# The modulation vector moves from TensorE to GpSimd, and the feed-forward changeovers are woven differently

## The chip, the cores and the metric

One core of a Trainium2 chip runs the whole program. The metric is device microseconds (us) of one execution, the median of several runs. The engines are named as in the profile: PE is TensorE, PEld its weight load, DVE VectorE, ACT ScalarE, POOL GpSimd, SP SyncE, which here only issues transfers. The profile page and the trace come from one profiled execution.

## The reference, cut to what matters

Two transformer layers of a first block run over 256 tokens of width 1024, and then one layer of a second block. Everything is float32. Each layer of the first block has two feed-forward parts around a mixer:

```python
x = x + 0.5 * swiglu(rmsnorm(x, g_ffn1[l]), w_ffn1_gate[l], w_ffn1_up[l], w_ffn1_down[l])
u = rmsnorm(x, g_mix[l])          # mixer: projections, three branches, gates, output
...
x = x + merged @ w_out[l]
x = x + 0.5 * swiglu(rmsnorm(x, g_ffn2[l]), w_ffn2_gate[l], w_ffn2_up[l], w_ffn2_down[l])
```

The second block is modulated by a vector c, which does not depend on x:

```python
c_act = jax.nn.silu(c)
mod = (c_act @ w_ada[l] + b_ada[l])[:, None, :]       # 1024 -> 6144
shift1, scale1, gate1, shift2, scale2, gate2 = jnp.split(mod, 6, axis=-1)
h = _rmsnorm(x, norm1_w[l]) * (1.0 + scale1) + shift1
x = x + gate1 * _mixer(h, ...)
h = _rmsnorm(x, norm2_w[l]) * (1.0 + scale2) + shift2
x = x + gate2 * _moe(h, ...)
```

The 32 experts of the second block (`_moe`) are all computed. The product `c_act @ w_ada`, 1024 by 6144, is what the change moves.

## The kernel before

Activations lie transposed, 1024 features as eight chunks of 128 partitions, 256 tokens along the free axis. Weights come from memory in tiles of 1.5 MB (128 x 3072) through a ring of four places that SP fills. A tile holds three **units** of 128 x 1024. Each unit is split in two on the chip: ACT rounds it to `u_hi` (`round_unit`, L576), DVE subtracts to get the rest `u_lo` (`low_unit`, L1096), and PE multiplies with both halves, so that a product of two float32 matrices is three products of rounded halves (L1873, L1876, L1877), or two where the rounded and the remaining half of the activations stand side by side in one 512-wide operand (L1901, L1904). There are four buffers of `u_hi` and `u_lo`; ACT may round unit k as soon as PE has begun unit k-3.

A layer is 207 units: 66 of the first feed-forward part (FFN1), 14 of queries and keys (QK), 16 of values, 37 of gates and branches, 8 of the output product (OUT), 66 of the second feed-forward part (FFN2). A feed-forward part has 22 tiles of 128 hidden features, and each takes three units: gate, up and down. For each, PE makes gate and up; ACT moves half of the gate result out of PSUM (L611), DVE adds the other half and scales it (L1172, L1178), ACT takes silu (L620), DVE scales (L1184), ACT moves half of up (L615), DVE adds (L1186), multiplies (L1188), rounds (L1190) and subtracts (L1192) to give `acts`, which `down` multiplies. PE's order is gate and up of tile i+1, then down of tile i.

At the end of a part the sum is added to x chunk by chunk: PE counts `down_done` for each of four PSUM banks, DVE adds a bank to x (L1234), ACT rounds it with the next gain (`round_x`, L597) and squares it, DVE makes the remainder (`low_x`, L1127) and counts `h_ready`, for which PE waits before the two chunks of that bank. This is called a changeover here.

The modulation is made by PE out of 16 further tiles of the ring. `ada_tile` (L1986) multiplies one such tile with the padded column vector `cpad`; DVE turns the result (L1144), `ada_sums` (L1994) adds quarters, DVE copies the result to `mod` (L1150). The 16 tiles stand in pairs at eight places (`ADA_PLACES`): at the changeover to QK, inside the first unit of OUT, at the changeover to FFN2 and at that to FFN1 of layer 1, and at the beginning of the second block. Which unit lies in which ring tile is set by `SECTIONS`. All order is written out by hand; engines meet through semaphores alone.

POOL does little: a few transfers, three multiplications late in the program.

## Time and profile before

| | |
|---|---|
| time, median of 3 runs | 2569.1 us (2567.81 to 2571.1) |
| span of the profiled execution, first to last instruction | 2566.8 us |
| PE busy | 2532.3 us, 99% of the span |
| DVE busy | 1562.2 us, 61% |
| ACT busy | 949.1 us, 37% |
| POOL busy | 14.4 us, 1% |
| granted TensorE clock, mean | 0.999 |

The profiled execution is one of its own, and the three runs are timed without a profile; the span lies 2.3 us under their median. Times inside the program are given in us from the span's start. Layer 0 runs to about 657 us, layer 1 to about 1306 us, the mixer of the second block to about 1620 us, and the experts to the end. A busy PE in this table means that some matmul was in flight.

### The profile page before, as it was taken

Reading aid. Unit: us, or ns where it says so; the run is one execution under the profiler, and the core shown is the slowest. Engines: PE = TensorE matmul, PEld = TensorE weight load, DVE = VectorE, ACT = ScalarE, POOL = GpSimd, SP = SyncE. Lnnn points to the kernel's source line nnn. Section 1 sums busy time; section 2 is a strip of 40 time slices with the busy share of each in tenths; the row PEclk is TensorE's granted clock in tenths of the full one; section 3 lists DMA queues with packets and bytes.
Section 4 is the critical chain, followed back from the end, with each engine's and each line's share of the span. In section 5 each row is a group of like instructions: output and inputs, shape, how many; then the busy total and the mean of one; then the engine's idle time right before and its main releaser. Section 6 shows DMA issues by size and latency. Waiting matters only on the chain.

```text
span 2566.8 us, 45389 instructions
## 1 busy us (share of the span) xinstructions
PE 2532.3 (99%) x18060; PEld 1989.4 (78%) x18061; DVE 1562.2 (61%) x2987; ACT 949.1 (37%) x1581; POOL 14.4 (1%) x15
## 2 busy tenths in 40 slices
PE   9999999999999999999999999999999999999998
PEld 7999799899899979989988899755555555555554
DVE  7776766777877766677786795544443434343434
ACT  5454554544544455454454554311111111111111
POOL 0000000000000000000000000000000000000000
PEclk9999999999999999999999999999999999999999
DMA  9655245654554534565554236999999999999997
GB/s 292 245 189 215 108 153 189 255 188 179 222 186 182 221 111 172 197 255 188 184 188 169 103 144 222 376 426 428 428 429 429 428 429 429 428 429 429 429 428 295
DMA packets 70937, 705.82 MB, mean 275 GB/s; under 512 B 11175, under 2 KB 11431, under 8 KB 14311
## 3 DMA queue, kind: packets, MB, share of 16 engines
q1 hardware_dynamic: 65736, 695.69, 67.6%
q0 software_dynamic: 5056, 7.99, 1.3%
q8 instruction: 116, 1.90, 0.3%
q14 instruction: 29, 0.24, 0.0%
HBM read 699.95 MB, written 3.67 MB: 274 GB/s over the span
## 4 chain that ended last, share of the span: by engine, by line
PE 87%; DMA 5%; DVE 5%; ACT 2%; issue 1%; SPq 0%; DVEq 0%; ACTq 0%
PE ps L2484 15%; PE ps L1901 12%; PE ps L1873 10%; PE ps L1876 10%; PE ps L1877 10%; PE ps L2508 8%; PE ps L1904 6%; DMA slot<-in_experts 4%; PE ps L2459 4%; PE ps L2521 2%; PE ps L2494 1%; PE ps L1917 1%; PE ps L1921 1%; PE ps L1920 1%; DVE u_lo L1096 1%
## 5 line engine op out<-in xcount | busy, mean ns | idle before, releaser
L1096 DVE TENSOR_TENSOR u_lo<-ring,u_hi 128x1024 fp32r<-128x1024 f32 x500 | 609.1, 1224 | 279.7 <-ACT u_hi L576 272.6
L576 ACT ACTIVATE u_hi<-ring 128x1024 fp32r<-128x1024 f32 x498 | 523.4, 1055 | 361.1 <-PE ps L1873 185.1
L1901 PE MATMUL ps<-hs,u_hi 128*128 128x512 f32 x1408 | 502.7, 399 | 1.3 <-DVE hs L1127 1.3
L2484 PE MATMUL ps<-slot,xg 128*64 128x256 f32 x4096 | 465.6, 379 | 2.9 <-DMA slot<-in_experts 2.9
L2484 PEld LDWEIGHTS ps<-slot,xg 128*64 128x64 f32 x4096 | 293.3, 137 | 207.0 <-issue 63.3
L1904 PE MATMUL ps<-hs,u_lo 128*128 128x256 f32 x1408 | 395.3, 281 | 0.0
L1901 PEld LDWEIGHTS ps<-hs,u_hi 128*128 128x128 f32 x1408 | 264.7, 188 | 66.4 <-DVE hs L1127 2.8
L1873 PE MATMUL ps<-hs,u_hi 128*128 128x256 f32 x1000 | 287.8, 288 | 1.7 <-DVE hs L1127 1.2
L1876 PE MATMUL ps<-hs,u_hi 128*128 128x256 f32 x1000 | 282.9, 283 | 0.0
L1877 PE MATMUL ps<-hs,u_lo 128*128 128x256 f32 x1000 | 282.8, 283 | 0.0
L1904 PEld LDWEIGHTS ps<-hs,u_lo 128*128 128x128 f32 x1408 | 266.1, 189 | 0.1
L2508 PE MATMUL ps<-slot,eact 128*64 128x512 f32 x1020 | 246.8, 605 | 0.4 <-DVE eact L1766 0.4
L1728 DVE SCALAR_TENSOR_TENSOR y_tok<-ps,wt,y_tok 128x512 f32<-128x512 f32 x128 | 90.1, 746 | 188.4 <-PE ps L2521 188.4
L1873 PEld LDWEIGHTS ps<-hs,u_hi 128*128 128x128 f32 x1000 | 191.6, 192 | 10.6 <-ACT mqk L847 4.2
L1873 PE MATMUL ps<-acts,u_hi 128*128 128x256 f32 x704 | 199.3, 283 | 0.3 <-DVE acts L1192 0.3
L1876 PE MATMUL ps<-acts,u_hi 128*128 128x256 f32 x704 | 199.3, 283 | 0.0
L1877 PE MATMUL ps<-acts,u_lo 128*128 128x256 f32 x704 | 199.2, 283 | 0.0
L1022 ACT ACTIVATE hid_tok<-ps 128x256 f32<-128x256 f32 x128 | 49.2, 384 | 389.1 <-PE ps L2484 389.1
L1876 PEld LDWEIGHTS ps<-hs,u_hi 128*128 128x128 f32 x1000 | 191.8, 192 | 0.3
L1877 PEld LDWEIGHTS ps<-hs,u_lo 128*128 128x128 f32 x1000 | 191.7, 192 | 0.0
L1026 ACT ACTIVATE sig<-glu 128x128 f32<-128x128 f32 x128 | 39.6, 309 | 281.9 <-DVE glu L1759 281.9
L1873 PEld LDWEIGHTS ps<-acts,u_hi 128*128 128x128 f32 x704 | 133.7, 190 | 4.6 <-DVE acts L1192 0.6
(395 smaller groups left out, 3540.0 us busy)
## 6 DMA issues: line engine op xcount, KB each, us to landing
slot<-in_experts SPq DMA_DIRECT2D x251, 1536.0 KB, 24.9
ring<-in_stream SPq DMA_DIRECT2D x183, 1536.0 KB, 6.4
slot<-in_experts SPq DMA_DIRECT2D x5, 1024.0 KB, 6.1
bias<-bias_rows POOLq DMA_DIRECT2D x2, 1280.0 KB, 11.4
konst<-in_konst POOLq DMA_DIRECT2D x1, 2272.0 KB, 11.2
slot<-in_experts SPq DMA_DIRECT2D x4, 512.0 KB, 29.2
bias_rows<-vecs POOLq DMA_DIRECT2D x3, 512.0 KB, 12.0
x_tok<-in_x SPq DMA_DIRECT2D x1, 1024.0 KB, 4.9
```

Of the source, the lines that this page charges most:

```text
L576: nc.scalar.activation(u_hi[buffer_of(l, k)][:, :], raw_unit(l, k), ACT.Copy).then_inc(unit_hi, 1)
L1096: nc.vector.tensor_tensor(u_lo[b][:, :], raw, u_hi[b][:, :].bitcast(F32), ALU.subtract).then_inc(unit_lo, 1)
L1728: nc.vector.scalar_tensor_tensor(out=ys, in0=ps[:, banks[half], :], scalar=wt[:, t, 0, bass.ds(e, 1)], in1=ys, op0=ALU.mult, op1=ALU.add). ...
L1873: mm = mm_(dst, hi, x_hi, start=first, stop=False, skip_group_check=True)
L1876: mm_(dst, hi, x_lo, start=False, stop=False, skip_group_check=True)
L1877: return mm_(dst, lo, x_hi, start=False, stop=last, skip_group_check=True)
L1901: mm = mm_(ps[:, bank, :], hi[:, b], src[:, c, :, :], start=c == 0, stop=False, skip_group_check=True)
L1904: mm = mm_(ps[:, bank, 0:TOK], lo[:, b], src[:, c, 0, :], start=False, stop=c == DC - 1, skip_group_check=True)
L2459: mm = mm_(ps[:, bank, c * CAP:(c + 1) * CAP], h_tok[:, t, c * P:(c + 1) * P], place[:, t, 0:CAP], start=t == 0, stop=t == TT - 1)
L2484: mm = mm_(ps[h * CAP:(h + 1) * CAP, j % 2, 0:2 * P], xg[:, r % 2, k * PAIRS + c, :], w[:, at:at + 2 * P], start=k == 0 and c == 0, stop=k ...
L2508: mm = mm_(ps[h * CAP:(h + 1) * CAP, 4, :], eact[:, j % 2, k, :], w[:, h * 512:h * 512 + 512], start=j == 0 and k == 0, stop=j == PAIRS - ...
L2521: mm_(ps[:, banks[h], :], placeT[rows, b, t * P:(t + 1) * P], outd[rows, :], start=True, stop=True).then_inc(scat_ready, 1)
```

## The change

The matrix `w_ada` is stored transposed, three columns of the result in each of 128 partitions of a tile, 16 tiles as before. POOL loads them on its own queue into two places of their own, `ada_w`, and c into `c_rows`, spread over all partitions. ACT applies silu to `c_rows` in FFN2 of layer 0. POOL multiplies each tile with `c_rows` in six pieces of 512 and then adds halves onto halves until one number is left of each 1024, with a wait on its own semaphore after each level. It begins when OUT of layer 0 has ended (`out_ready`). The buffers lie where layer 1's attention has its own, so ACT and DVE wait in layer 1 for `ada_done`, DVE ahead of the first `scores` and ACT ahead of `take_proj`. PE's `ada_tile` and `ada_sums`, DVE's `turn_ada` and `take_ada` and the 16 ring tiles go.

PE's order in a feed-forward part becomes gate and up of tile i+2, then down of tile i. The last two downs (`last_downs`) are interleaved by bank, so that the first bank is complete earlier. After a changeover PE takes the two chunks of a bank in the first two units before it waits for the next bank (`project_two`, `gate_and_up`), where it went through one unit and then the next. ACT and DVE split one more unit ahead at these places.

```diff
+            pool.wait_ge(out_ready, OUTS)
+            pool.dma_start(c_rows[:, :], c_in.to_broadcast([P, D])).then_inc(c_landed, 16)
+            load_ada(0)
+            load_ada(1)
+            pool.wait_ge(c_ready, 1)
+            halves = (512, 256, 128, 64, 32, 16, 8, 4, 2)
...
+            for n in range(ADA_TILES):
...
+                    for part in (slice(0, D // 2), slice(D // 2, D)):
+                        pool.tensor_tensor(ada_terms[:, col, part], ada_w[n % 2][:, col, part], c_rows[:, part], ALU.mult).then_inc(ada_step, 1)
+                s += 2 * ADA_COLS
+                pool.wait_ge(ada_step, s)
+                if n + 2 < ADA_TILES:
+                    load_ada(n + 2)
+                for h in halves:
+                    for cs in ([slice(col, col + 1) for col in range(ADA_COLS)] if h > 128 else [slice(0, ADA_COLS)]):
+                        pool.tensor_tensor(ada_terms[:, cs, 0:h], ada_terms[:, cs, 0:h], ada_terms[:, cs, h:2 * h], ALU.add).then_inc(ada_step, 1)
+                        s += 1
+                    pool.wait_ge(ada_step, s)
...
+                        if l > 0:
+                            v.wait_ge(ada_done, ADA_TILES)
                         scores(0)
...
+            def gate_and_up(l, k, h_count):
+
+                first, second = unit(l, k), unit(l, k + 1)
+                for b in range(OUTS):
+                    pe.wait_ge(h_ready, h_count + b)
+                    for i, (hi, lo) in enumerate((first, second)):
+                        for c in (2 * b, 2 * b + 1):
...
+                def last_downs(i, k):
+
+                    pe.wait_ge(act_ready, f_count(l, f, i))
+                    down_bank(i, k, 0, begin=True)
+                    down_bank(i, k, 1)
+                    pe.wait_ge(act_ready, f_count(l, f, i + 1))
+                    for b in range(OUTS):
+                        down_bank(i + 1, k + 1, b, last=True, begin=b == 2).then_inc(down_done, 1)
+                        if b < 2:
+                            down_bank(i, k, b + 2)
...
-                        up_gate(2 + s, k0 + 5 + 3 * s, g)
-                        down(1 + s, k0 + 7 + 3 * s, g)
-                down(FF_TILES - 1, k0 + 65, last=True)
-
-            def ada_tile(n, bank):
...
+                        up_gate(2 + s, k0 + 4 + 3 * s, g)
+                        down(s, k0 + 6 + 3 * s, g, first=isinstance(g, int) and s == 0)
+
+                four_tiles(0)
+                with pe.Fori(1, (FF_TILES - 2) // 4) as g:
+                    four_tiles(g)
+                last_downs(FF_TILES - 2, k0 + 64)
```

The first place is PE at the changeover from FFN1 to QK of layer 0. The names are out<-in; `acts` belongs to the last down, `ring,cpad` to the modulation, `hs` to the first unit of QK. Before, the order is:

```order
L1876 MATMUL ps<-acts,u_hi_65 128x256
L1877 MATMUL ps<-acts,u_lo_69 128x256
L1986 MATMUL ps<-ring,cpad 32x384 [waits tile_landed3,cpad_ready]
L1986 MATMUL ps<-ring,cpad 32x384 x7
L1986 MATMUL ps<-ring,cpad 32x384 [waits tile_landed0]
L1986 MATMUL ps<-ring,cpad 32x384 x7
L1873 MATMUL ps<-hs,u_hi_66 128x256 [waits h_ready,unit_lo]
L1876 MATMUL ps<-hs,u_hi_66 128x256
```

In the changed kernel the same place reads (u_hi_65 is the first unit of QK here, u_hi_66 the second):

```order
L1852 MATMUL ps<-acts,u_lo_68 128x256
L1848 MATMUL ps<-hs,u_hi_65 128x256 [waits h_ready,unit_lo]
L1851 MATMUL ps<-hs,u_hi_65 128x256
L1852 MATMUL ps<-hs,u_lo_69 128x256
L1848 MATMUL ps<-hs,u_hi_65 128x256
L1851 MATMUL ps<-hs,u_hi_65 128x256
L1852 MATMUL ps<-hs,u_lo_69 128x256
L1848 MATMUL ps<-hs,u_hi_66 128x256
L1851 MATMUL ps<-hs,u_hi_66 128x256
L1852 MATMUL ps<-hs,u_lo_70 128x256
```

The 16 modulation matmuls are gone from between the last down and the first unit of QK, and the second unit follows after two chunks of the first.

The second place is POOL, which had no instruction here before; these are the first of 16 such tiles, from the end of OUT of layer 0 on.

```order
L535 DMA c_rows<-in_c 128x1024 [waits out_ready]
L532 DMA ada_w_99<-in_ada 128x3072
L532 DMA ada_w_100<-in_ada 128x3072
L546 ISA
L546 TENSOR_TENSOR ada_terms<-ada_w_99,c_rows 128x512 [waits ada_landed0,c_ready]
L546 TENSOR_TENSOR ada_terms<-ada_w_99,c_rows 128x512 x5
L532 DMA ada_w_99<-in_ada 128x3072 [waits ada_step]
L553 TENSOR_TENSOR ada_terms<-ada_terms 128x512 x3
L553 TENSOR_TENSOR ada_terms<-ada_terms 128x256 [waits ada_step]
L553 TENSOR_TENSOR ada_terms<-ada_terms 128x256 x2
L553 TENSOR_TENSOR ada_terms<-ada_terms 128x3x128 [waits ada_step]
L553 TENSOR_TENSOR ada_terms<-ada_terms 128x3x64 [waits ada_step]
```

So POOL gets 20 additions and multiplications for each tile, 320 in all, and 17 transfers to issue, all new.

The third place is DVE in layer 1, at the first scores of the attention. Before:

```order
L1096 TENSOR_TENSOR u_lo_71<-ring,u_hi_67 128x1024 [waits unit_hi]
L1096 TENSOR_TENSOR u_lo_68<-ring,u_hi_64 128x1024 [waits unit_hi]
L1310 SCALAR_TENSOR_TENSOR S_93<-ps,bias 128x768 [waits logits_ready,bias_landed]
L1315 TENSOR_REDUCE small<-S_93 128x1 [waits scores_made]
L1096 TENSOR_TENSOR u_lo_69<-ring,u_hi_65 128x1024 [waits unit_hi]
```

In the changed kernel:

```order
L1100 TENSOR_TENSOR u_lo_70<-ring,u_hi_66 128x1024 [waits unit_hi]
L1100 TENSOR_TENSOR u_lo_67<-ring,u_hi_63 128x1024 [waits unit_hi]
L1290 SCALAR_TENSOR_TENSOR S_92<-ps,bias 128x768 [waits logits_ready,ada_done,bias_landed]
L1295 TENSOR_REDUCE small<-S_92 128x1 [waits scores_made]
L1100 TENSOR_TENSOR u_lo_68<-ring,u_hi_64 128x1024 [waits unit_hi]
```

The scores of layer 1 now also wait until POOL has made all of `mod`, and the splitting of weight units stands behind them on DVE.

## Rows read from the trace of the kernel before

**Rows 1.** The page's first section: busy time, share of the span, instructions.

```profile
span 2566.8 us, 45389 instructions
PE 2532.3 (99%) x18060; PEld 1989.4 (78%) x18061; DVE 1562.2 (61%) x2987; ACT 949.1 (37%) x1581; POOL 14.4 (1%) x15
```

**Rows 2.** PE in order of time, first changeover to QK: start, length, instructions, [idle before].

```profile
199.45 0.28 PE L1873 MATMUL ps<-acts,u_hi 128*128 128x256 f32 x1
...
205.29 2.79 PE L1986 MATMUL ps<-ring,cpad 128*32 128x384 f32 x32
...
210.25 0.39 PE L1873 MATMUL ps<-hs,u_hi 128*128 128x256 f32 x1 [0.42 <-DVE hs L1127]
...
211.43 0.38 PE L1873 MATMUL ps<-hs,u_hi 128*128 128x256 f32 x1 [0.20 <-DVE hs L1127]
...
221.39 0.25 PE L1994 MATMUL ps<-adaT,quarters 128*32 128x6 f32 x8
```

**Rows 3.** DVE in order of time, last tile of FFN1, layer 0.

```profile
201.31 0.42 DVE L1192 TENSOR_TENSOR acts<-gu,acts 128x256 fp32r<-128x256 f32 x1
```

**Rows 4.** PE in order of time at other places of the modulation pairs.

```profile
443.73 2.79 PE L1986 MATMUL ps<-ring,cpad 128*32 128x384 f32 x32
...
472.58 0.49 PE L1901 MATMUL ps<-hs,u_hi 128*128 128x512 f32 x1 [0.33 <-DVE hs L1127]
...
663.93 0.50 PE L1901 MATMUL ps<-hs,u_hi 128*128 128x512 f32 x1 [0.42 <-DVE hs L1127]
...
1314.00 0.47 PE L1917 MATMUL ps<-u_hi,hs 128*128 128x512 f32 x1 [1.31 <-DVE hs L1459]
```

**Rows 5.** DVE in order of time, inside OUT of layer 0.

```profile
445.02 0.43 DVE L1401 TENSOR_TENSOR ms<-mraw,ms 128x256 fp32r<-128x256 f32 x1 [0.48 <-ACT ms L809]
```

**Rows 6.** DVE in order of time, two successive tiles of FFN2, layer 0.

```profile
563.74 1.23 DVE L1096 TENSOR_TENSOR u_lo<-ring,u_hi 128x1024 fp32r<-128x1024 f32 x1 [0.98 <-ACT u_hi L576]
...
572.26 1.23 DVE L1096 TENSOR_TENSOR u_lo<-ring,u_hi 128x1024 fp32r<-128x1024 f32 x1 [0.97 <-ACT u_hi L576]
```

**Rows 7.** DVE groups from 487 to 904 us: busy us, mean ns, idle us before.

```profile
L1096 DVE TENSOR_TENSOR u_lo<-ring,u_hi 128x1024 fp32r<-128x1024 f32 x144 | 175.8, 1223 | 53.9 <-ACT u_hi L576 50.5 <-ACT u_hi L585 0.9
...
L1178 DVE TENSOR_TENSOR gu<-gu,rstd 128x256 f32<-128x256 f32 x42 | 17.8, 425 | 1.4
...
L1186 DVE TENSOR_TENSOR gu<-ps,gu 128x256 f32<-128x256 f32 x42 | 17.8, 424 | 11.9 <-ACT gu L615 11.9
L1172 DVE TENSOR_TENSOR gu<-ps,gu 128x256 f32<-128x256 f32 x42 | 17.8, 423 | 26.1 <-ACT gu L611 26.1
...
L1190 DVE CAST acts<-gu 128x256 fp32r<-128x256 f32 x42 | 12.3, 294 | 1.4
```

**Rows 8.** ACT in order of time, the beginning of FFN2, layer 0.

```profile
484.72 0.36 ACT L615 ACTIVATE gu<-ps 128x256 f32<-128x256 f32 x1
```

**Rows 9.** POOL groups, shapes apart.

```profile
L560 POOL TENSOR_TENSOR konst<-konst,gate_rows 128x1024 f32<-128x1024 f32 x1 | 2.4, 2367 | 27.8 <-DVE xg L1746 27.8
...
L2795 POOL MEMSET const-uint8-127<- 128x1 uint8 x1 | 0.1, 102 | 0.0
```

**Rows 10.** POOL in order of time, its three late multiplications.

```profile
1607.10 1.90 POOL L554 TENSOR_TENSOR diag<-konst,mod 128x1024 f32<-128x1024 f32 x1 [647.71 <-PE ps L1877]
1636.81 2.37 POOL L560 TENSOR_TENSOR konst<-konst,gate_rows 128x1024 f32<-128x1024 f32 x1 [27.82 <-DVE xg L1746]
2558.11 2.35 POOL L564 TENSOR_TENSOR y_normed<-y_tok,norm_rows 128x1024 f32<-128x1024 f32 x1 [918.94 <-DVE y_tok L1728]
```

**Rows 11.** DVE in order of time, beside those three.

```profile
1608.25 1.82 DVE L1096 TENSOR_TENSOR u_lo<-ring,u_hi 128x1024 fp32r<-128x1024 f32 x1 [1.65 <-ACT u_hi L576]
...
1636.82 2.38 DVE L1803 TENSOR_SCALAR flagf<-konst,fullest 128x3 f32<-128x3 f32 x1
...
2558.52 0.74 DVE L1728 SCALAR_TENSOR_TENSOR y_tok<-ps,wt,y_tok 128x512 f32<-128x512 f32 x1
```

**Rows 12.** Tile S in layer 1: length in ns, and when its first instruction started.

```profile
L1310 DVE SCALAR_TENSOR_TENSOR S<-ps,bias x1: 951/951/951, 904.2 to 904.2; 128x768 f32<-128x768 f32 x1
```

More of the change, by code:

```diff
@@ L756, in _ @@
                 a.wait_ge(rtok_taken, l + 1)
+                if l > 0:
+                    a.wait_ge(ada_done, ADA_TILES)
                 for r in range(4):
@@ L1199, in ffn @@
                 if l > 0 or f > 0:
-                    for i in range(2):
-                        turn_ada((6 if f == 0 else 4 + 8 * l) + i, 2 + i)
-                if f == 1:
                     low_unit(l, k0 + 2)
+                    low_unit(l, k0 + 3)
                 gate_of(0)
-                if l == LAYERS - 1 and f == 1:
-                    take_ada(2, 6)
                 if l == 0 and f == 0:
@@ L1420, in _ @@
                 low_merged(DC - 1)
-                for i in range(2):
-                    turn_ada(8 * l + 2 + i, i)
                 def add(b):
@@ L1905, in project_wide, with project_two @@
                 return mm
+            def project_two(l, k, bank, h_count):
+                first, second = unit(l, k), unit(l, k + 1)
[3 more added lines that the diff above has]
+                        for c in (2 * b, 2 * b + 1):
+                            cs = slice(c * P, (c + 1) * P)
+                            mm = products(ps[:, bank, i * TOK:(i + 1) * TOK], hi[:, cs], lo[:, cs], hs[:, c, 0, :], hs[:, c, 1, :], i == c == 0, c == DC - 1,
+                                          begin=c == (0 if i == 0 else DC - 2))
+                return mm
+            def gate_and_up(l, k, h_count):
+                first, second = unit(l, k), unit(l, k + 1)
+                for b in range(OUTS):
+                    pe.wait_ge(h_ready, h_count + b)
+                    for i, (hi, lo) in enumerate((first, second)):
+                        for c in (2 * b, 2 * b + 1):
+                            cs = slice(c * P, (c + 1) * P)
+                            mm = mm_(ps[:, i, :], hi[:, cs], hs[:, c, :, :], start=c == 0, stop=False, skip_group_check=True)
+                            if c == (0 if i == 0 else DC - 2):
+                                mm.then_inc(unit_started, 1)
+                            mm = mm_(ps[:, i, 0:TOK], lo[:, cs], hs[:, c, 0, :], start=False, stop=c == DC - 1, skip_group_check=True)
+                        if b == OUTS - 1:
+                            mm.then_inc((gate_ready, up_ready)[i], 1)
             def project_tok(l, k, c, banks, widths, last, h_count=None):
@@ L1936, in up_gate, with down_bank @@
                     project_wide(l, k + 1, bank + 1, hs, g).then_inc(up_ready, 1)
-                def down(i, k, g=0, first=False, last=False):
+                def down_bank(i, k, b, g=0, first=False, last=False, begin=False):
                     a = (i - 1) % 4
-                    pe.wait_ge(act_ready, f_count(l, f, i, g))
-                    hi, lo = unit(l, k, g)
-                    for m in range(DC):
-                        b = slice(m * P, (m + 1) * P)
-                        mm = products(ps[:, DOWN + m // 2, m % 2 * TOK:(m % 2 + 1) * TOK], hi[:, b], lo[:, b], acts[:, a, 0, :], acts[:, a, 1, :],
-                                      first and m % 2 == 0, last, begin=m == 0)
-                        if last and m % 2:
-                            mm.then_inc(down_done, 1)
@@ L1949, in ffn @@
-                first_ada = None if l == 0 and f == 0 else 6 if f == 0 else 4 + 8 * l
-                if first_ada is not None:
-                    for i in range(2):
-                        ada_tile(first_ada + i, 2 + i)
-                    pe.wait_ge(ada_row, first_ada)
-                up_gate(0, k0)
+                    hi, lo = unit(l, k, g)
+                    for m in (2 * b, 2 * b + 1):
+                        cs = slice(m * P, (m + 1) * P)
+                        mm = products(ps[:, DOWN + b, m % 2 * TOK:(m % 2 + 1) * TOK], hi[:, cs], lo[:, cs], acts[:, a, 0, :], acts[:, a, 1, :],
+                                      first and m % 2 == 0, last, begin=begin and m % 2 == 0)
@@ L2726, in lay_out @@
         assert len(units) == LU
-        tiles = np.empty((STARTS[l + 1] - STARTS[l], P, TILE), np.float32)
-        edges = [k for k, _ in SECTIONS[l]] + [LU]
-        for (k, t), end in zip(SECTIONS[l], edges[1:]):
-            tiles[t:t + (end - k) // TILE_UNITS] = tiles_of(units[k:end])
-        for n, (at, t) in enumerate(ADA_PLACES):
-            if at == l:
-                tiles[t] = ada[n]
-        parts.append(tiles)
+        parts.append(tiles_of(units))
     w_in = i["w_in_2"][0]
@@ L2746, in lay_out @@
     assert len(units) == SU
-    t = tiles_of(units)
-    parts += [t[:1], ada[14:], t[1:]]
+    parts.append(tiles_of(units))
     w_exp = i["w_exp_in_2"][0]
```

203 lines of the change are left out of this document (66 added, 137 removed).

## Prediction

> **What bounds the kernel now.** I read the page first: PE is busy for 2532.3 of 2566.8 us, and every other engine far less [rows 1]. So anything that leaves PE's stream shortens the time, and anything that makes PE wait lengthens it. Then I read the order of time on PE at the places of the change. A modulation pair takes 2.79 us of PE's stream [rows 2], and there are eight pairs. Each pair fills a time in which PE would otherwise wait for new activations; behind it PE still waits 0.42 and 0.20 us at the changeover to QK [rows 2]. Last I read DVE, which feeds PE: in the steady feed-forward part a tile repeats after 572.26 - 563.74 = 8.52 us [rows 6], and DVE works there three splittings of 1.223 us, six operations of about 0.425 (three of the six groups are shown) and one of 0.294, 6.5 us together [rows 7]. It idles some 2.0 us in each tile: the idle times ahead of the splitting and of the two PSUM additions, 53.9, 26.1 and 11.9 us over 42 tiles and the QK units behind them [rows 7]. This idle time is the cover for whatever slows DVE.
>
> **What PE gives back.** A tile of 8.52 us is 72 slots of 256 columns (16 chunks of 512 and 256 columns, and 24 products), so a slot is 0.118 us and a chunk of gate or up 0.355 us.
> QK, two changeovers: the pair and the two waits go, as the interleaved bank order leaves 1.42 us of work between one `h_ready` and the next: 2.79 + 0.42 + 0.20 = 3.41 each, 6.8 us.
> OUT, two pairs: the last merged chunk is ready at 445.45 [rows 5], and the pair begins at 443.73 [rows 4]. Without it PE waits 1.72 us, so 1.07 each is won, 2.1 us.
> FFN2, two changeovers: the last bank is not ready before 472.58 [rows 4], pair or no pair. Before, two gate chunks and eight of up come after it, and now four chunks in all: 6 x 0.355 = 2.1 each, 4.2 us.
> FFN1 of layer 1, one: 2.79 and the 0.42 us wait [rows 4], 3.2 us.
> The pair at the second block fills a wait for DVE that goes on for 1.31 us after it [rows 4]: nothing.
> The four groups of `ada_sums`, 0.25 us each [rows 2]: 1.0 us.
> Against these stands `last_downs`. The last up has left PE at 199.45 [rows 2] and its `acts` are ready at 201.31 + 0.42 = 201.73 [rows 3], 2.28 us later. Now only two banks, 12 slots or 1.42 us, lie in between, so PE waits some 0.86 us at the end of each of four parts: 3.4 us lost.
> Sum: 6.8 + 2.1 + 4.2 + 3.2 + 1.0 - 3.4 = 14 us won.
> The later down costs PE nothing in the steady part: the same products stand in another order, and the waits for `acts` there are already hidden behind other units. The transfers are the same 16 tiles on another queue; each has more than 14 us (the arithmetic of one tile, below) to land. DVE loses 16 transposes and is not the worse for it.
>
> **What POOL costs.** A tile of the transposed matrix is 3072 multiplications and 3069 additions per partition. POOL's nearest row takes 2367 ns for 1024 elements [rows 9], 2.31 ns each, so a tile takes 14.2 us and all sixteen 227 us. With a fixed cost of 0.1 us as in POOL's smallest row [rows 9] for each of 320 instructions it is 259 us. Nine pieces per tile have 512 elements (1.18 us), three 256 (0.59), eight are smaller. POOL may begin once ACT has made silu of c behind its move at 484.72 [rows 8], and must be done when layer 1's first scores start, at 904.2 [rows 12]: 419 us. By itself it would fit.
>
> It is not by itself. POOL's multiplication of 1607.10 ends at 1609.00 [rows 10]; a splitting that begins at 1608.25 takes 1.82 us instead of 1.23 [rows 11] and ends as if it had started 0.15 us before POOL's recorded end. The one-input `flagf`, three numbers wide, begins at 1636.82 beside POOL's 2.37 us and takes 2.38 us [rows 10, 11]. But the addition out of PSUM at 2558.52, in the middle of POOL's third instruction, has its usual length, 0.74 us [rows 10, 11]. I read this as one port that a POOL instruction holds to its end, and that DVE needs when two tensors come from SBUF or when it handles two numbers at a time. The Trainium skill says so too (GPSIMD Engine Reference, section 8, Key points: the interfaces are shared, with contention for two-port modes and for two SBUF inputs), and speaks against the change. Its page Advanced Engine Details and Errata (VectorE Performance Modes, Mode Summary) names two-port instructions alone; by that the splitting would not be held, only the 0.294 us cast once in a tile, and the time would be that of the first rival. The splitting of 1.82 us is against it.
>
> In a feed-forward tile eight DVE instructions need the port: three splittings, four operations of two SBUF tensors, one cast: 3 x 1.223 + 4 x 0.425 + 0.294 = 5.66 us. Beside that, DVE has 2.0 us idle and 0.85 us on PSUM additions, 2.9 us that POOL may have free.
> *Every one waits.* If the two take turns, each of the eight waits for a piece. The twelve long pieces meet 1.5 tiles and hold DVE for 9 x (1.18 - 0.15) + 3 x (0.59 - 0.15) = 10.6 us, of which 1.5 x 2.9 = 4.3 are covered: 6.3 us over, 16 times: 100 us. POOL is then done in about 16 x 2.5 = 40 feed-forward tiles, just in time.
> *Every second waits.* Then twelve long pieces spread over three tiles: 10.6 - 8.7 = 1.9 us over, 16 times: 30 us. But POOL is behind: three tiles of 8.5 us and 1.9 for the long pieces alone make 16 x 27.5 = 440 us against 419 + 30, and the eight small pieces and the waits between them come on top, at 3 us or so per tile 48. DVE then stands at the scores for some 40 us: 70 us in all.
> *From the other side.* Two sizes of DVE rows, 425 ns for 256 and 1223 for 1024 [rows 7], give 1.04 ns per element and 0.16 us fixed. If DVE holds the port for the elements alone, its demand over the window is 204 us (without the fixed part) instead of 175.8 + 4 x 17.8 + 12.3 = 259. POOL less 0.15 us per instruction is 179. Together 383 us, which fits into 419: no stall. With whole lengths it is 259 + 227 = 486, or 518 with the fixed costs: 67 to 99 us too much.
> PE has a reserve of some 7 us, which is spent once: a unit may be rounded three units (8.5 us) before it is used, and splitting it takes 1.2. I take 65 us, a little under the lower of the two ways of taking turns, since the gaps between POOL's dependent additions give DVE free turns.
> By the Trainium skill alone (GPSIMD Engine Reference, section 3.1, 4497 ns for 2048 elements), POOL's work would be an estimated 288 us, and the port sum about 548.
>
> **Sum.** From the profiled span, 2566.8 - 14 + 65 = 2617.8 us. The runs' median stands 2.3 us over this span, and I add that: 2620 us, 2.0% slower. DVE is late first; behind it the units, so PE waits for `u_lo` throughout FFN2 of layer 0 and FFN1 of layer 1.
>
> **The rivals.** *The port fits (faster).* The demand is 383 us as above, POOL slips into DVE's idle time, and only the 14 us count: 2555 us. For it: only two instructions of DVE were seen to be held, each once, by pieces of 1024 elements, and no row shows how long DVE keeps POOL out. Against it: 91% of a port with turns to take leaves little room, and DVE's chain in a tile (6.5 of 8.52 us) allows 2.0 us. It decides from a stall below 14 us.
> *POOL starves (slower).* DVE takes the port whenever it has work and POOL gets only what is free: 42 x 2.9 = 122 us, and some 20 in QK. About 85 us of work are left at 904.2, and DVE, with the splittings queued behind its scores, waits for them (ACT's own wait, ahead of the value projections, comes later and is covered by this one): 2569 - 14 + 85 = 2640 us. PE would be full in the feed-forward parts and stand still at the values of layer 1.
> *The two cancel.* A stall of 10 to 20 us leaves 2564 to 2574 us; nothing but a chance meeting of sizes speaks for it.
>
> **How the numbers follow.** Turn-taking with a stall of 35 to 105 us: 0.50, from 2590 to 2660 us. Starving: 0.12. More than all of this, as when the fixed costs are larger: 0.03. Cancelling: 0.10. Fitting: 0.25. About 0.2% (5 us) is what a measurement tells from no change, so faster 0.25, same 0.10, slower 0.65. The likeliest gives 2620 us. The range leaves out a part of the fitting case below 2552 and the upper end of the slow ones above 2662.
>
> **What the profile would show.** Right: POOL busy from 487 us on, splittings beside it much longer than 1.23 us, PE idle before L1876 and L1848 for `u_lo` in FFN2 of layer 0 and FFN1 of layer 1 and nowhere else, tiles of 10 us and more there; some 2.5 us less (3.41 - 0.86) at the changeover to QK of layer 0, which comes before POOL begins. Wrong: splittings of 1.8 us but PE full (the port fits), or a long wait of DVE for `ada_done` (starving), or POOL's pieces much shorter than 1.18 us.

## The result and the profile after

The changed kernel takes 2659.0 us (median of four runs, 2656.6 to 2660.5), the kernel before in the same comparison 2570.1 us (four runs, 2567.8 to 2573.0). The ratio is 1.0345, with a 95% interval of 1.0332 to 1.0357: 3.4% slower. The profiled execution took 2659.8 us, its span is 2658.0 us.

The first section of the page of the changed kernel, which answers to [rows 1], and two rows of its fifth:

```profile
span 2658.0 us, 45069 instructions
PE 2547.6 (96%) x17772; PEld 2010.0 (76%) x17773; DVE 1720.7 (65%) x2966; ACT 943.7 (36%) x1581; POOL 400.3 (15%) x352
...
L1100 DVE TENSOR_TENSOR u_lo<-ring,u_hi 128x1024 fp32r<-128x1024 f32 x500 | 680.0, 1371 | 247.2 <-ACT u_hi L586 243.5
...
L1848 PE MATMUL ps<-acts,u_hi 128*128 128x256 f32 x704 | 212.5, 302 | 54.8 <-DVE u_lo L1100 49.7
```

The modulation's matmuls have left PE, and yet PE is idle for longer. The 500 splittings take 1371 ns on the average. Where that happens is seen in the windows of the changed kernel (length, busy time and number of instructions of PE, PEld, DVE, ACT and POOL, then the granted clock of PE, the DMA share and GB/s):

```profile
203.00:440.00 237.00, 234.25 (x1715) 217.96 (x1714) 156.95 (x229) 125.57 (x203) 0.00 (x0) 1.00 0.42 153
...
490.00:700.00 210.00, 179.80 (x1066) 161.73 (x1067) 207.34 (x192) 75.72 (x114) 200.87 (x173) 0.91 0.56 207
700.00:880.00 180.00, 142.20 (x818) 124.33 (x816) 177.03 (x164) 67.77 (x106) 172.53 (x152) 0.91 0.48 179
...
960.00:1200.00 240.00, 235.52 (x1728) 219.25 (x1727) 155.28 (x224) 122.82 (x198) 0.59 (x1) 1.00 0.44 163
```

Between 490 and 880 us, the second feed-forward part (FFN2) of layer 0 and the first (FFN1) of layer 1, DVE is busy 99% and 98% of the time, POOL 96%, and PE 86% and 79%. In the other two windows PE is busy for 98% or more. In the kernel before the first of the two stretches reads:

```profile
490.00:700.00 210.00, 209.05 (x1381) 188.32 (x1380) 162.57 (x261) 107.97 (x161) 0.00 (x0) 1.00 0.53 196
```

The loss lies in this one stage, and there the engine without idle time is DVE (5.6 us idle in 390), not PE. DVE's groups between 490 and 700 us (the rows of before are [rows 7]):

```profile
L1100 DVE TENSOR_TENSOR u_lo<-ring,u_hi 128x1024 fp32r<-128x1024 f32 x57 | 112.7, 2003 | 0.0
L1174 DVE TENSOR_TENSOR gu<-gu,rstd 128x256 f32<-128x256 f32 x19 | 21.9, 1150 | 0.0
L1180 DVE CAST acts<-gu 128x256 fp32r<-128x256 f32 x19 | 17.3, 913 | 0.6
L1182 DVE TENSOR_TENSOR acts<-gu,acts 128x256 fp32r<-128x256 f32 x19 | 16.0, 841 | 0.7
L1178 DVE TENSOR_TENSOR gu<-gu 128x256 f32<-128x256 f32 x19 | 15.9, 835 | 0.7
L1168 DVE TENSOR_TENSOR gu<-gu,rstd 128x256 f32<-128x256 f32 x20 | 15.6, 779 | 0.7
L1164 DVE TENSOR_TENSOR gu<-ps,gu 128x256 f32<-128x256 f32 x20 | 8.2, 411 | 0.0
```

This is the plainest reading of the case. Every 256-wide operation with two tensors in SBUF takes 1.8 to 2.7 times its 425 ns, the cast 913 instead of 294, the splitting 2003 instead of 1223. The addition with one tensor out of PSUM (L1164) takes 411 ns, no more than before. So what slows DVE lies on the SBUF side, where POOL works too. The Trainium skill (SBUF — State Buffer, section "SBUF: two separate sides") says that the pair of ports is a lock, held for a whole instruction by whichever engine starts first, while the other stands still; these rows agree with it.

The waiting is mutual. POOL's groups in the changed kernel (480 to 900 us):

```profile
L546 POOL TENSOR_TENSOR ada_terms<-ada_w,c_rows 128x512 f32<-128x512 f32 x96 | 159.3, 1691 | 17.2 <-ACT c_rows L663 16.0
L553 POOL TENSOR_TENSOR ada_terms<-ada_terms 128x512 f32<-128x512 f32 x48 | 72.7, 1541 | 0.5
L553 POOL TENSOR_TENSOR ada_terms<-ada_terms 128x256 f32<-128x256 f32 x48 | 55.6, 1184 | 1.3
```

The shortest of the 96 multiplications took 1281 ns, the mean is 1691: some 0.4 us of each, on the average, is read here as waiting for DVE. Behind DVE stands PE, which waits for split units (total us, times, longest us; 480 to 960 us):

```profile
PE ps L1848 <- DVE u_lo L1100: 49.7, 21, 6.2
PE ps L1876 <- DVE u_lo L1100: 8.9, 5, 3.1
```

### The profile page after: what moved, and what is told of

It reads as the page before. It is cut to its first block, busy times and chain, and to the rows that moved or that the text cites. A ratio compares the mean times of both kernels' runs of the same rounds, so it can differ in the third digit from the quotient of the medians.

```text
span 2658.0 us, 45069 instructions
## 1 busy us (share of the span) xinstructions
PE 2547.6 (96%) x17772; PEld 2010.0 (76%) x17773; DVE 1720.7 (65%) x2966; ACT 943.7 (36%) x1581; POOL 400.3 (15%) x352
## 4 chain that ended last, share of the span: by engine, by line
PE 73%; DVE 15%; issue 5%; DMA 5%; ACT 2%; DVEq 0%; SPq 0%; ACTq 0%
PE ps L2451 15%; PE ps L1848 8%; PE ps L1851 8%; PE ps L1852 8%; PE ps L2475 8%; PE ps L1876 7%; DVE u_lo L1100 6%; DMA slot<-in_experts 4%; PE ps L2426 4%; PE ps L1879 4%; PE ps L2488 2%; DVE gu L1174 1%; PE ps L2461 1%; DVE acts L1180 1%; PE ps L1919 1%
## 5 line engine op out<-in xcount | busy, mean ns | idle before, releaser
L1100 DVE TENSOR_TENSOR u_lo<-ring,u_hi 128x1024 fp32r<-128x1024 f32 x500 | 680.0, 1371 | 247.2 <-ACT u_hi L586 243.5
L1876 PE MATMUL ps<-hs,u_hi 128*128 128x512 f32 x1360 | 489.6, 403 | 9.1 <-DVE u_lo L1100 8.9
L1879 PE MATMUL ps<-hs,u_lo 128*128 128x256 f32 x1360 | 384.2, 283 | 0.0
L1852 PE MATMUL ps<-hs,u_lo 128*128 128x256 f32 x1000 | 283.5, 284 | 0.0
L1848 PE MATMUL ps<-acts,u_hi 128*128 128x256 f32 x704 | 212.5, 302 | 54.8 <-DVE u_lo L1100 49.7
L1879 PEld LDWEIGHTS ps<-hs,u_lo 128*128 128x128 f32 x1360 | 260.0, 191 | 0.1
L553 POOL TENSOR_TENSOR ada_terms<-ada_terms 128x512 f32<-128x512 f32 (+8 forms) x208 | 211.7, 1030 | 10.5
L1851 PE MATMUL ps<-acts,u_hi 128*128 128x256 f32 x704 | 209.6, 298 | 0.0
L1852 PE MATMUL ps<-acts,u_lo 128*128 128x256 f32 x704 | 209.2, 297 | 0.0
L1848 PEld LDWEIGHTS ps<-acts,u_hi 128*128 128x128 f32 x704 | 144.6, 205 | 65.0 <-DVE u_lo L1100 41.8
L1852 PEld LDWEIGHTS ps<-hs,u_lo 128*128 128x128 f32 x1000 | 192.0, 192 | 0.0
## 6 DMA issues: line engine op xcount, KB each, us to landing
konst<-in_konst POOLq DMA_DIRECT2D x1, 2272.0 KB, 10.9
```

The source lines that it names most:

```text
L553: pool.tensor_tensor(ada_terms[:, cs, 0:h], ada_terms[:, cs, 0:h], ada_terms[:, cs, h:2 * h], ALU.add).then_inc(ada_step, 1)
L1100: nc.vector.tensor_tensor(u_lo[b][:, :], raw_unit(l, k), u_hi[b][:, :].bitcast(F32), ALU.subtract).then_inc(unit_lo, 1)
L1848: mm = mm_(dst, hi, x_hi, start=first, stop=False, skip_group_check=True)
L1851: mm_(dst, hi, x_lo, start=False, stop=False, skip_group_check=True)
L1852: return mm_(dst, lo, x_hi, start=False, stop=last, skip_group_check=True)
L1876: mm = mm_(ps[:, bank, :], hi[:, b], src[:, c, :, :], start=c == 0, stop=False, skip_group_check=True)
```

## The experiments

Three theories were to be told apart. **The port:** DVE and POOL take turns, DVE becomes the bound, and the loss is set by how the turns fall. **The clock:** PE's granted clock of 0.91 in that stage is a cause of its own; in the changed kernel the trace records 14 stretches at the lower level (1.2 GHz) there, 75.1 us together, so they can have cost 38 us at most. **The weave:** the new order of the units or the modulation's transfers cost time themselves. "The arithmetic" below is POOL's multiplications and additions.

**Without the arithmetic.**

```diff
-    for col in range(ADA_COLS):
-        for part in (slice(0, D // 2), slice(D // 2, D)):
-            pool.tensor_tensor(ada_terms[:, col, part], ada_w[n % 2][:, col, part], c_rows[:, part], ALU.mult).then_inc(ada_step, 1)
...
+    pool.tensor_tensor(mod[:, n * ADA_COLS:(n + 1) * ADA_COLS].unsqueeze(2), ada_w[n % 2][:, :, 0:1],
+                       c_rows[:, 0:ADA_COLS].unsqueeze(2), ALU.mult).then_inc(ada_done, 1)
```

> The changed kernel without GpSimd's multiplications and additions but for one of three elements per modulation tile; the modulation is wrong, its tiles are still loaded. Theory of the held port: all of the loss is GpSimd's arithmetic, so this shows what the rest of the change is worth: 2570 less the 14 us that TensorE gives back, 2555 us (2550 to 2560), and between 490 and 900 us a granted clock of 1.00 and u_lo groups of 1223 ns again. Rival, the new weave of units or the modulation's transfers cost the time: no faster than before, 2570 or more.

Measured: 2549.6 us (2549.2 to 2554.1), ratio to before 0.9924 (0.9907 to 0.994). The weave theory falls: the rest of the change wins 20.0 us, 6 more than forecast, and the arithmetic costs 2659.0 - 2549.6 = 109.4 us. The clock is granted in full, and splittings take what they did before (490 to 880 us):

```profile
L1089 DVE TENSOR_TENSOR u_lo<-ring,u_hi 128x1024 fp32r<-128x1024 f32 x138 | 168.5, 1223 | 47.4 <-ACT u_hi L575 45.0
```

**Shorter and longer pieces.**

```diff
-    for part in (slice(0, D // 2), slice(D // 2, D)):
+    for part in [slice(at, at + 256) for at in range(0, D, 256)]:
...
+    for part in (slice(0, D),):
```

The first line is the changed kernel's, with 20 instructions per tile (the expectations call them 22, a miscount). The second makes short pieces, 29 per tile, with the long additions cut likewise (one addition of 3 x 128 elements per tile stays whole); the third long ones, 13 per tile, with each addition over all three columns.

> GpSimd's instructions of at most 256 elements, 29 per tile in place of 22; the same elements. Two forms of the port theory. By total occupancy (VectorE loses in proportion to GpSimd's busy time, whatever the length of a piece): the same as the changed kernel or a little more for the added starts, 2655 to 2670 us. By turns (one GpSimd instruction for one of VectorE's): some 9.3 GpSimd instructions per feed-forward tile as now, so 464 instructions last 50 feed-forward tiles where 42 are there, each tile near 10.6 us, and the scores wait for the rest: 2650 to 2700 us, with a wait at the scores of layer 1.

Measured: 2617.8 us (2617.1 to 2620.1), ratio 1.0185 (1.0168 to 1.0202).

> GpSimd's instructions as long as they can be (1024 elements for a product, three columns at once in the additions), 13 per tile in place of 22; the same elements. By total occupancy: 2645 to 2660 us. By turns (each VectorE instruction with two operands in SBUF waits for a whole GpSimd instruction): 208 instructions, done after about 22 feed-forward tiles of some 16 us, so about 165 us lost in place of 100: 2700 us or more, and a tail of feed-forward tiles of 8.5 us before the scores.

Measured: 2704.6 us (2698.0 to 2705.7), ratio 1.0514 (1.0496 to 1.0532). POOL does the same additions and multiplications in all three, and the loss against 2549.6 us is 68, 109 and 155 us, in the order of the pieces' length. "By total occupancy" is out: the long pieces should have cost no more than the others. Turn-taking is right for the long pieces. For the short ones it came near in the pace (9.3 instructions per tile expected, 10.3 measured) and was wrong about the time: tiles are shorter than expected (9.6 instead of 10.6 us), and POOL is done at 955.9 us, before layer 1's first scores start at 957.7, so that no wait for it shows there. A window of the kernel with short pieces:

```profile
490.00:700.00 210.00, 186.08 (x1148) 168.00 (x1147) 206.88 (x217) 89.98 (x137) 202.29 (x214) 0.95 0.54 205
```

The same window of the kernel with long pieces:

```profile
490.00:700.00 210.00, 145.98 (x831) 127.54 (x832) 207.90 (x154) 58.78 (x90) 198.98 (x139) 0.87 0.50 187
```

The last count in brackets is POOL's: 214 and 139, and 173 in the changed kernel's window above, with 7, 10 and 9 DMA issues among them. Feed-forward tiles are counted by their additions out of PSUM and their casts in the same stretch: 20 and 20 with short pieces, 20 and 19 in the changed kernel, 16 and 15 with long ones. So POOL makes 207 / 20, 164 / 19.5 and 129 / 15.5 operations per tile: 10.3, 8.4 and 8.3. DVE has eight instructions in a tile that need the port. So it is about one for one (a little more of POOL's where its pieces are short), and the length of a piece sets the length of a tile (the time between two casts is 9.6, 10.9 and 13.6 us, averaged from 495 to 650 us).

This gives a balance, which the prediction drew for the twelve long pieces of a modulation tile alone. In each tile in which POOL works, some of its time lies in DVE's free time and costs nothing; all the rest is lost. Short pieces need more turns, so they spread over more tiles and use more free time. The shortest multiplications of 256, 512 and 1024 elements took 728, 1281 and 2364 ns, or 2.13 ns per element and 0.18 us fixed. POOL's own time is estimated from that.

| kernel | own time, us | instructions | tiles at the pace above | lost, us | free per tile, us |
|---|---|---|---|---|---|
| short pieces | 294 | 464 | 45 | 68 | (294 - 68) / 45 = 5.0 |
| changed kernel | 268 | 320 | 38 | 109 | 4.2 |
| long pieces | 247 | 208 | 25 | 155 | 3.7 |

The column on the right is worked out from the loss, not measured, so the table alone proves nothing; the two kernels with products alone, below, test it. The prediction had 2.9 us.

**Filling PE's waits.**

```diff
+    def fill(n):
+        for j in range(n):
+            mm_(ps[:, DOWN + j % OUTS, :], zeros[:, :], hs[:, j, :, :], start=False, stop=False, skip_group_check=True)
...
     for s in range(4):
+        if filled:
+            fill(6)
         up_gate(2 + s, k0 + 4 + 3 * s, g)
```

> Six more 512-wide matmuls by a tile of zeros ahead of each feed-forward tile but the first and last few, in the second feed-forward part of layer 0 and the first of layer 1; they add zero. They fill TensorE's waits, so that the granted clock there comes nearer to 1.00 than 0.91. If the stage is bound by VectorE at the port, the time stays: 2655 to 2665 us. If the stretches at 1.2 GHz themselves cost what the rows suggest at most (38 us), the time falls to 2620 to 2640 us.

Measured: 2665.5 us (2664.7 to 2669.6), ratio 1.0374 (1.0356 to 1.0391). PE's longest group of waits in this kernel (480 to 960 us):

```profile
PE ps L1850 <- DVE u_lo L1101: 26.8, 11, 5.5
```

And the window:

```profile
490.00:700.00 210.00, 193.56 (x1156) 173.32 (x1156) 205.43 (x191) 76.66 (x115) 201.11 (x172) 0.94 0.57 210
```

PE waits 27 instead of 50 us for `u_lo`, 51.2 us are left at the lower level in place of 75.1, and the time does not fall; it rises by 6 us, which was not taken apart (the added matmuls are work for PE too). The clock came only part of the way back, to 0.94 and 0.92, so this is not a run at full clock. But a third of the time at the lower level is gone and none of the 38 us came back. What rules the clock out as the bound is DVE: it is busy for 98% and 99% of the stage as before, and its 5.6 us of idle time in the changed kernel are about all that a faster PE could give back there. The lower clock fills time in which PE would have waited.

**The products alone, free and paced.** If the balance holds, the same work spread over more tiles must cost less. Both kernels multiply in pieces of 256 and leave out nearly all additions; the second has the lines marked +, where t counts feed-forward tiles from the third of FFN2 on, and goes on in FFN1 of layer 1.

```diff
     for part in [slice(at, at + 256) for at in range(0, D, 256)]:
+        if piece % 5 == 0:
+            t = piece // 5
+            pool.wait_ge(unit_lo, unit_count(0, FFN2 + 8 + 3 * t) if t < 20 else unit_count(1, FFN1 + 8 + 3 * (t - 20)))
         pool.tensor_tensor(ada_terms[:, col, part], ada_w[n % 2][:, col, part], c_rows[:, part], ALU.mult).then_inc(ada_step, 1)
```

> GpSimd makes the products alone, in pieces of 256, and nearly all additions are left out (the modulation is wrong): 12 products and one small addition per tile, 208 instructions, as fast as it gets on. By the theory of turns it gets on by some 9 instructions per feed-forward tile, so it works during 23 tiles; its own time is 192 x 0.6 to 0.7 = 115 to 130 us; of that 23 x 2.9 = 67 us lie in VectorE's free time, and 48 to 63 us are lost against the kernel without its arithmetic: 2597 to 2613 us. If the loss were in proportion to GpSimd's elements (half of them left: half of 109 us): 2604 us, which is the same here; the paced run tells them apart.

Measured: 2575.6 us (2573.5 to 2579.6), ratio 1.002 (1.0011 to 1.003), 26 us above the kernel without the arithmetic. The sign was right and the size half: 143 us of own time less 26, over 208 / 8.3 = 25 tiles (8.3 instructions per tile here too: 183 beside 22 tiles from 490 to 700 us), is 4.7 us of free time per tile, within the table's 3.7 to 5.0 and not the 2.9 us that the expectation used.

> The same products in the same pieces, but GpSimd waits after each five for the next feed-forward tile, so that its work spreads over 39 tiles in place of 23. By the theory of turns 5 x 0.65 = 3.2 us of GpSimd and 5.66 us of VectorE make 8.9 us in a tile of 8.52 at most, so nearly nothing is lost: 2550 to 2565 us. If a GpSimd instruction costs VectorE the same whenever it runs, the same as the free run, about 2600 us.

Measured: 2550.8 us (2549.8 to 2553.5), ratio 0.9927 (0.9911 to 0.9944). Nothing is lost. The window of the paced kernel:

```profile
490.00:700.00 210.00, 209.52 (x1377) 190.86 (x1377) 198.11 (x266) 108.96 (x164) 117.38 (x132) 1.00 0.66 250
```

POOL's products and DVE's casts in the same stretch:

```profile
L547 POOL TENSOR_TENSOR ada_terms<-ada_w,c_rows 128x256 f32<-128x256 f32 x114 | 108.7, 981 | 90.4 <-DVE u_lo L1096 89.8
...
L1176 DVE CAST acts<-gu 128x256 fp32r<-128x256 f32 x25 | 15.9, 634 | 0.9
```

Casts are still held (634 ns instead of 294) and products still wait (981 instead of 728), but PE is busy for 209.5 of 210 us. Five products per tile of 0.73 us are 3.6 us, just less than the smallest free time in the table. Being held costs nothing by itself; exceeding the free time does. The pace also fixes where in a tile POOL begins, behind a splitting; no run separates that from the number of pieces.

**The sums on VectorE.** A version meant to beat both kernels: DVE multiplies and sums a whole column in one instruction, one after most feed-forward tiles; POOL only loads, into three buffers.

```diff
+    def ada_sum(j):
+        n, col = j // ADA_COLS, j % ADA_COLS
+        ...
+        nc.vector.tensor_tensor_reduce(ada_w[n % 3][:, col, :], ada_w[n % 3][:, col, :], c_rows[:, :], 1.0, 0.0,
+                                       ALU.mult, ALU.add, mod[:, j:j + 1]).then_inc(ada_done, 1)
...
     low_unit(l, kg + 5, g)
...
+    for j in range((sums + 4 * g + s) * ADA // 40, (sums + 4 * g + s + 1) * ADA // 40):
+        ada_sum(j)
```

> The whole computation, with the modulation's columns made by VectorE: one instruction that multiplies a column of 1024 by c and sums it, after most feed-forward tiles of the second part of layer 0 and the first of layer 1, 48 in all; GpSimd only loads. Estimate of one: the 1.22 us of the splitting of the same 1024 elements. The theory that VectorE and GpSimd take turns, and that only what exceeds VectorE's free 2.9 us of a feed-forward tile costs anything: 48 x 1.22 = 59 us lie in 42 x 2.9 = 120 us that are free, so the time is that of the kernel without GpSimd's arithmetic, 2550 us (2548 to 2556), and it beats both kernels. Rival, order counts more than the sum: an instruction of 1.2 us at the end of a tile makes the next u_lo late by what exceeds the 0.98 us gap there, 0.25 to 0.5 us a tile: 2560 to 2570 us.

Measured: 2553.2 us (2551.6 to 2556.4), ratio to before 0.9931 (0.9914 to 0.9948): 0.7% faster than before and 106 us faster than the changed kernel. Its groups on DVE between 480 and 860 us:

```profile
L1082 DVE TENSOR_TENSOR u_lo<-ring,u_hi 128x1024 fp32r<-128x1024 f32 x133 | 162.2, 1221 | 2.5 <-ACT u_hi L568 0.6
L1142 DVE CUSTOM_DVE_ANT_0 ada_w<-ada_w,c_rows 128x1024 f32<-128x1024 f32 x48 | 57.9, 1219 | 0.0
```

The 57.9 us lie in DVE's idle time, which stood ahead of the splittings before [rows 7] and is nearly gone there (2.5 us left). PE waits for `u_lo` once between 470 and 900 us, for 0.4 us.

**Where the 20 us come from.** The kernel before, with one of the eight matmuls of each modulation tile:

```diff
-    for i in range(2):
-        for q in range(4):
-            mm = mm_(ps[32 * q:32 * q + 32, bank, 0:384], cpad[:, 2 * q + i, :], w[:, 2 * q + i, :], start=i == 0, stop=i == 1)
+    mm = mm_(ps[0:32, bank, 0:384], cpad[:, 0, :], w[:, 0, :], start=True, stop=True)
```

> The kernel before with one of the eight matmuls of each modulation tile (the modulation is wrong). It shows what TensorE's modulation matmuls alone cost in the kernel before: if they are all that the change gives back on TensorE, 16 tiles x 7/8 x 1.4 us = 19 us, 2551 us (2548 to 2555), as the changed kernel without GpSimd's arithmetic. If the sharing of chunks and the lag by two steps bring a part of it, 2556 us or more.

Measured: 2569.8 us (2566.9 to 2572.6), ratio 0.9995 (0.9985 to 1.0004): nothing is won, a plain miss. PE in order of time at the changeover of [rows 2], in this kernel:

```profile
204.99 1.48 PE L1984 MATMUL ps<-ring,cpad 128*32 128x384 f32 x4
207.25 0.36 PE L1873 MATMUL ps<-hs,u_hi 128*128 128x256 f32 x1 [0.79 <-DVE hs L1127]
...
208.55 0.39 PE L1873 MATMUL ps<-hs,u_hi 128*128 128x256 f32 x1 [0.35 <-DVE hs L1127]
...
209.95 0.39 PE L1873 MATMUL ps<-hs,u_hi 128*128 128x256 f32 x1 [0.42 <-DVE hs L1127]
```

The pair is 1.3 us shorter, and 0.79 and 0.35 us of new waits for `hs` take its place. From 205 to 1290 us PE waits 8.5 us for `hs` instead of 2.5, and from 1100 to 1130 us, where the second of the changeovers to FFN2 lies, the granted clock is 0.94 instead of 1.00. The matmuls filled a wait; taking them out wins nothing unless something else fills it. Three kernels with VectorE's sums undo what might: one ends the feed-forward parts in plain order (the upper half of the edit), one leaves the changeovers unshared (the lower half for QK, and the same for gate and up), one does both:

```diff
-    down_bank(i, k, 0, begin=True)
-    down_bank(i, k, 1)
+    down(i, k)
     pe.wait_ge(act_ready, f_count(l, f, i + 1))
...
-    project_two(l, QK0, 0, l * 12 + 5).then_inc(qk_ready, 1)
+    project(l, QK0, ps[:, 0, 0:TOK], hs, h_count=l * 12 + 5)
+    project(l, QK0 + 1, ps[:, 0, TOK:2 * TOK], hs).then_inc(qk_ready, 1)
```

> The kernel with VectorE's column sums (2553 us), and the last two output tiles of each feed-forward part in plain order: all four banks of the one, then all four of the other. What is left to explain is why taking the matmuls out of the kernel before won nothing and the changed kernel without GpSimd's arithmetic won 20 us. Theory: the changeovers wait for new activations, and the interleaved order of the last banks covers that wait; in plain order the last banks end 0.71 us apart in place of 1.42, and each of four changeovers loses 1.4 to 2.8 us: 2559 to 2565 us. Rival, the prediction's term: the interleaved end makes TensorE wait 0.86 us for the last activations, which plain order covers with 2.85 us of work: 2550 us.

Measured: 2556.5 us (2552.7 to 2557.3), ratio 0.995 (0.9933 to 0.9966).

> The kernel with VectorE's column sums, with the changeovers unshared: the first weight unit of a part takes all chunks before the second begins. Theory as above, that the sharing covers the waits for activations: the work of the second unit on the first three pairs of chunks (6 x 0.355 us) lies behind the last wait instead of before it, so up to 2.1 us at each of five changeovers: 2557 to 2564 us. Rival, the interleaved ends suffice by themselves: no change, 2551 to 2556 us.

Measured: 2564.9 us (2560.9 to 2567.1), ratio 0.9978 (0.9968 to 0.9987).

> Both undone. If these two are what the changeovers win, all of the 18 us against the kernel before is lost again but for what the matmuls cost beyond the waits that they filled: 2566 to 2572 us. If something else wins it (the stream with fewer tiles, the sums of the modulation on TensorE): well below that, 2553 to 2562 us.

Measured: 2563.0 us (2561.2 to 2569.0), ratio 0.9973 (0.9963 to 0.9983), between its two expectations.

Executions differ by some 3.6 us in their first 30 us (last section), which blurs steps of a few us. So the traces are compared from the end of the last `down` product of FFN1 in layer 0 to that of FFN2 in layer 1:

| kernel | first end, us | last end, us | between |
|---|---|---|---|
| before | 205.37 | 1305.79 | 1100.4 |
| before, one matmul per tile | 205.06 | 1305.11 | 1100.1 |
| changed, without the arithmetic | 205.08 | 1286.61 | 1081.5 |
| VectorE's sums | 208.67 | 1292.61 | 1083.9 |
| the same, plain ends | 205.14 | 1290.23 | 1085.1 |
| the same, unshared | 208.70 | 1302.86 | 1094.2 |
| the same, both undone | 205.04 | 1299.19 | 1094.2 |

The sharing of chunks at the changeovers is worth 10.2 us, the interleaved end some 1 us with it and nothing without it; from one trace of each kernel, 1 us can hardly be told from nothing. VectorE's sums cost 2.4 us. With both undone the kernel is still 6.3 us ahead of the kernel before; the rest of the pairs, their sums and transposes are gone there, and these 6.3 us were not taken apart further. In the unshared kernel PE waits at the changeover to FFN2 of layer 0 for what the sharing covered:

```profile
471.87 0.80 PE L1878 MATMUL ps<-hs,u_hi 128*128 128x512 f32 x1 [2.21 <-DVE hs L1113]
```

The waits are only some half of the 10.2 us: from 205 to 1290 us PE waits 9.6 us for `hs` in the unshared kernel and 3.7 us in the shared one. Behind this wait the clock falls to its lower level: the next chunks follow each other in 0.64 us instead of 0.35, for some 3 us. The windows of the unshared kernel around the two changeovers to FFN2:

```profile
460.00:490.00 30.00, 27.03 (x166) 24.13 (x165) 22.65 (x37) 18.27 (x28) 2.13 (x4) 0.94 0.82 321
1100.00:1130.00 30.00, 27.02 (x161) 24.16 (x160) 20.06 (x32) 16.88 (x27) 0.00 (x0) 0.89 0.33 113
```

With VectorE's sums and shared chunks both show a clock of 1.00. The missing 0.06 and 0.11 of 30 us are 5.1 us, an estimate of the clock's part. PE is the bound here, so here a lower clock costs time, as it did not in the stage that DVE bounds.

## Why the prediction was right, and where not

The forecast was 2620 us, and 2659.0 came. The sign and the mechanism held, DVE and POOL taking turns at one port; the size of the stall did not. That the time still lies in the 2590 to 2660 us forecast for turn-taking is luck in part: the measured stall is above the 35 to 105 us of that case, and PE's larger gain brings the time back under its end.

- *PE gives back 14 us:* 20.0 measured, in the kernel without the arithmetic. Of the terms, `last_downs` (3.4 us lost) did not appear: the last product of FFN1 in layer 0 ends at 205.08 us, 0.3 us before that of the kernel before, and PE waits for `acts` at the end of no part. That is more than half of the 6 us. "Only two banks lie in between" was the wrong step: since PE now makes gate and up two tiles ahead, the whole `down` of the third tile from the end also stands between the last up and the wait, 24 slots more, 36 or 4.3 us in all. In the kernel without the arithmetic the last up chunk and the end of its `acts` are these:

```profile
195.92 0.40 PE L1865 MATMUL ps<-hs,u_hi 128*128 128x512 f32 x1
198.15 0.42 DVE L1171 TENSOR_TENSOR acts<-gu,acts 128x256 fp32r<-128x256 f32 x1
```

  `acts` is ready at 198.57, and PE comes to it at 200.6. Two terms came out as forecast. In OUT 1.72 us of waiting was expected in place of each pair, and in place of the pair at the second block a wait of 2.79 + 1.31 = 4.1 us:

```profile
PE ps L1908 <- DVE hs L1429: 4.0, 1, 4.0
PE ps L1837 <- DVE ms L1372: 3.4, 2, 1.7
```

  The rest of the 6 us was not taken apart. The claim that the interleaved bank order takes the place of the pair and of the waits behind it at QK was right in kind; the shared chunks do it more than the interleaved ends do.
- *One port, held by a POOL instruction to its end:* shown. Two-SBUF operations grow (the splitting from 1223 to 2003 ns) beside unchanged PSUM additions (411 ns), the loss goes with POOL's arithmetic, and it grows with the piece.
- *DVE is late first, then units, then PE:* shown by the windows and by PE's waits. `u_lo` is named first in this stage; waits for `hs` (6.2 us) and `acts` (5.0 us) come behind it.
- *A stall of 65 us:* 109 measured. This is the term that was mis-sized. Of the two ways of taking turns, "every one waits" (100 us) was right, and the reason for going lower, that the gaps between dependent additions give DVE free turns, was wrong: POOL made 8.4 instructions per tile beside DVE's eight, and with every length tried 8 or more. That the 100 us came near 109 is luck too, as two errors met: only the twelve long pieces were counted, over 1.5 tiles with 2.9 us free in each, where by the table above twenty pieces, 16.8 us of POOL's time, meet 2.4 tiles with some 4.2 us free (6.3 us over in the forecast, 6.8 measured, 16 times).
- *POOL's pieces:* the shortest were 1281 and 728 ns, where 1180 and 590 were assumed, and each carries some 0.2 us that does not shrink with its size. POOL's own time was 268 us by estimate, not 227 (259 with fixed costs), which alone would add some 40 us to the stall. The free time per tile, some 4 us by the same estimate rather than 2.9, goes the other way. Of the eight pieces called smaller than 256 one has 384 elements. The prediction's estimate from the Trainium skill alone (GPSIMD Engine Reference, section 3.1) does not work out: 16 x 6141 elements at 4497 ns for 2048 are 216 us, not 288, and the port sum is then 475 us, not 548. Neither number entered the forecast.
- *The rivals:* the port did not fit. POOL did not starve: its arithmetic ended at 884.6 us, and the scores of layer 1 began at 998.6. It did wait for DVE, and that is why its pace is one for one.
- *PE's clock* was not in the prediction. It fell to 0.91 in the stage, and neither the filled kernel nor DVE's idle time gives a sign that this cost anything there. At the changeovers, where PE is the bound, it is a term of its own.
- *The profile's marks* (POOL busy from the start of FFN2, splittings over 1.23 us, PE waiting for `u_lo` there, tiles of 10 us and more) all came. The gain at the changeover to QK in layer 0 was larger than the 2.5 us forecast: the first scores start at 257.83 us before and at 253.23 without the arithmetic, 4.6 us earlier, of which 0.3 were there already at the end of FFN1. In the changed kernel itself they come as long after that end as without the arithmetic (48.2 us; 52.5 before).

## What to carry to other kernels

Work given to POOL beside a busy DVE was paid in DVE's time here, since most of DVE's operations have two tensors in SBUF: count the turns per unit of work, add up DVE's free time over the units in which POOL runs, and what exceeds it is lost. Short pieces made the loss smaller here (68 instead of 109 us), and for the products alone a pace set by DVE's own progress made it nothing; the whole arithmetic was not paced. And one instruction on DVE that multiplies and sums (57.9 us in all) was cheaper than twenty per tile on POOL. Matmuls that seem to cost PE time may fill a wait: look at what stands behind them before counting their removal as a gain. Look at PE's clock there too: by estimate half of what the unshared changeovers lost was the lower clock behind the waits.

## What the runs showed of the hardware that was not expected

- An execution's first microseconds vary with when PE's clock rises. Two rows of the changed kernel, eight matmuls of the same size twice, differ by a factor of two:

```profile
13.28 3.78 PE L2005 MATMUL ps<-sq,konst 128*128 128x256 f32 x8
...
20.05 1.89 PE L2005 MATMUL ps<-sq,konst 128*128 128x256 f32 x8
```

  The trace's records of the clock begin with the full level, at 17.7 us in this execution; that PE ran at the lower one (1.2 GHz) until then is read from these lengths. In five of the 13 profiled executions the first record stands at 17.7 to 19.0 us, in the others at 9.0 to 10.8, and the end of FFN1 in layer 0 follows: 208.7 to 209.2 us in the five, 205.0 to 205.4 in the others. It is some 3.6 us, 0.14% of the time.
- DVE and POOL alternate about one for one over pieces from 256 to 1536 elements (10.3, 8.4 and 8.3 of POOL's to eight of DVE's); neither starves the other.
- DVE's multiplication with a sum along 1024 elements takes 1219 ns, no more than the plain subtraction of the same size (1221), with 0.08 us to read the sum.
- PE's clock can fall at a changeover: in the unshared kernel PE waited 0.76 and then 2.21 us, and after that chunks took 0.64 instead of 0.35 us for some 3 us; the granted clock from 460 to 490 us is 0.94.
